# The squared lengths of the delta keys and queries: one float32 matmul replaced by two fp32r matmuls, with GpSimd making the second part

**Profile.** One profiled execution on the slowest core, in us unless ns is written; L12 is line 12 of the kernel. 1 busy time (PEld: TensorE's weight loads), 2 busy tenths in 40 slices (PEclk: granted clock), 3 DMA queues, 4 the chain that ended last, 5 costly groups with the idle time before them and its releaser, 6 DMA issues.

```text
span 1310.1 us, 19372 instructions
## 1 busy us (share of the span) xinstructions
PE 1270.8 (97%) x7551; PEld 816.5 (62%) x7551; DVE 559.9 (43%) x1226; ACT 486.5 (37%) x1066; POOL 115.2 (9%) x167
## 2 busy tenths in 40 slices
PE   8999999999999999999999998999999999999996
PEld 7888588885787877454344433788877554344432
DVE  3325213262676584342222215677485342222224
ACT  3346333472753245212223223663235312223232
POOL 0000000000014321000000000004322000000000
PEclk9999999999999999979999999999999999999999
DMA  9753162322521124749999999221132859999994
GB/s 367 148 178 113 48 267 97 129 100 76 215 97 67 65 98 170 310 169 375 420 421 421 422 415 399 105 100 67 65 129 99 341 216 395 419 421 421 422 421 177
DMA packets 48848, 307.40 MB, mean 235 GB/s; under 512 B 5897, under 2 KB 6409, under 8 KB 16752
## 3 DMA queue, kind: packets, MB, share of 16 engines
q1 hardware_dynamic: 43760, 288.61, 55.8%
q0 software_dynamic: 3200, 8.16, 2.8%
q10 hardware_dynamic: 1792, 9.31, 1.9%
HBM read 301.05 MB, written 8.59 MB: 236 GB/s over the span
## 4 chain that ended last, share of the span: by engine, by line
PE 80%; DVE 12%; ACT 5%; issue 2%; DMA 1%; ACTq 0%; DVEq 0%; SPq 0%
PE ps L1149 22%; PE ps L1838 17%; PE ps L1865 9%; PE ps L1415 4%; PE ps L1189 4%; PE ps L1907 2%; PE ps L1928 2%; PE ps L1117 2%; PE ps L1157 1%; DVE projT L2790 1%; PE ps L1647 1%; DVE small L2789 1%; PE ps L1847 1%; DVE projT L2781 1%; PE ps L1538 1%
## 5 line engine op out<-in xcount | busy, mean ns | idle before, releaser
L1149 PE MATMUL ps<-hT,ring 128*128 128x272 f32 (+1 forms) x1776 | 420.3, 390 | 0.6 <-ACT hT L2025 0.6
L1149 PEld LDWEIGHTS ps<-hT,ring 128*128 128x128 f32 x1776 | 330.3, 190 | 62.7 <-issue 6.6
L1838 PE MATMUL ps<-ring,arena 128*64 128x512 f32 x416 | 139.0, 599 | 0.0
L3155 DVE TENSOR_TENSOR xo<-ps,xo 128x512 fp32r<-128x512 f32 x64 | 42.9, 689 | 100.6 <-ACT xo L2463 100.5
L3276 POOL TENSOR_TENSOR arena<-projT,cst 32x272 f32<-32x272 f32 x104 | 71.5, 687 | 115.8 <-DVE projT L2768 102.7
L1838 PE MATMUL ps<-projT,arena 128*64 128x512 f32 x240 | 80.0, 597 | 0.7 <-issue 0.7
L3146 DVE TENSOR_TENSOR arena<-arena,ps 128x256 f32<-128x256 f32 x32 | 13.5, 421 | 141.7 <-ACT arena L2450 141.2
L1838 PEld LDWEIGHTS ps<-ring,arena 128*64 128x64 f32 x416 | 40.2, 137 | 51.9 <-issue 51.1
L2448 ACT ACTIVATE arena<-ps 128x256 f32<-128x256 f32 x32 | 12.3, 383 | 138.4 <-PE ps L1838 138.4
L1415 PE MATMUL ps<-ring,projT 128*128 128x512 f32 x128 | 56.6, 596 | 0.0
L1189 PE MATMUL ps<-ring,arena 128*128 128x512 f32 x128 | 55.9, 593 | 0.0
(11 more groups left out here) (518 smaller groups left out, 2052.2 us busy)
## 6 DMA issues: line engine op xcount, KB each, us to landing
ring<-experts SPq DMA_DIRECT2D x72, 1024.0 KB, 17.3
ring<-w_in SPq DMA_DIRECT2D x62, 1024.0 KB, 5.1
projT<-experts SPq DMA_DIRECT2D x48, 1024.0 KB, 16.3
arena<-experts SPq DMA_DIRECT2D x22, 1024.0 KB, 12.4
prm<-experts SPq DMA_DIRECT2D x22, 1024.0 KB, 17.1
ring<-w_out SPq DMA_DIRECT2D x16, 1024.0 KB, 4.8
spare<-experts SPq DMA_DIRECT2D x12, 1024.0 KB, 15.0
lent<-experts SPq DMA_DIRECT2D x8, 1024.0 KB, 10.5
```

What stands on the lines that cost most here:

```text
L1149: mm = pe.matmul(ps[:, chunk_bank(blk, l, j), 0:ncols], w[:, j % 2, k, :], hT[:, k, T - ncols:T], start=(k == 0), stop=(k == KC - 1))
L1838: mm = pe.matmul(ps[64 * e:64 * e + 64, 0, :], xg[:, 4 * h + k, i % 2, 64 * e:64 * e + 64], w[e][:, k // 2, 512 * (k % 2):512 * (k % 2) + ...
L3155: v.tensor_tensor(low, ps[:, 4 + half, :], high, ALU.subtract).then_inc(s("pair_rows_copied"), 1)
```

**Old kernel.**

- median of 3 runs: 1310.67 us (1307.9 to 1312.12)
- profiled execution: 1311.87 us, span 1310.1 us
- TensorE (PE) busy: 1270.8 us, 97%
- PE weight loads (PEld) busy: 816.5 us, 62%
- VectorE (DVE) busy: 559.9 us, 43%
- ScalarE (ACT) busy: 486.5 us, 37%
- GpSimd (POOL) busy: 115.2 us, 9%

**Reference program.**

```python
def l2norm(x, eps=1e-6):
    return x * lax.rsqrt(jnp.sum(x * x, -1, keepdims=True) + eps)

def deltanet_group(q, k, v, z, b_logit, a_logit, conv_w, a_log, dt_bias, norm_g):
    qkv = jax.nn.silu(causal_dwconv(jnp.concatenate([q, k, v], -1), conv_w)).astype(F32)
    q, k, v = jnp.split(qkv, [DN_KEY, 2 * DN_KEY], axis=-1)
    q = l2norm(q.reshape(bsz, seq, DN_HEADS, DN_DK))
    k = l2norm(k.reshape(bsz, seq, DN_HEADS, DN_DK))
    ...
    o = chunk_gated_delta_rule(...)
```

**Patch.** ScalarE now writes the square rounded to fp32r (the high part, in the same place as before). GpSimd multiplies the chunk by itself in float32, waits for the high part, and subtracts it (the low part, one buffer for all chunks, so that part c waits for length c - 1). TensorE waits for both parts, then adds two matmuls of fp32r ones with the two parts in the same bank. `counting[:, 1, :]` is a tile of ones in fp32r that was there already.

```diff
--- before.py
+++ after.py
@@ -402,7 +402,10 @@
             return layer_sems[-1]
 
         ring = sb("ring", SLOTS, SLOT)
+        proj_at = -(-nc.sbuf_base // 32) * 32
         projT = sb("projT", N2, T)
+        assert nc.sbuf_base == proj_at + 4 * N2 * T
+        squares_high = nc.alloc_sbuf_tensor_at("squares_high", [P, 8, T], F32R, offset=proj_at + 4 * NK * T)
         res = sb("res", 3, D)
         hT = sb("hT", KC, T)
         prm = sb("prm", max(NP1, NP2))
@@ -791,6 +794,7 @@
         downw, ad = more(ad, SLOT)
         assert ad <= AR - 2 * D
         rtmp, _ = more(ONCE_AT + len(ONCE) * SLOT, T)
+        squares_low = halved("squares_low", ONCE_AT + len(ONCE) * SLOT, T)
 
         odT = projT[:, NK:NK + 4, :]
 
@@ -953,8 +957,14 @@
         upper_made = counted(order, ("keys",))
         made = counted(order, ("keys", "level_q"))
         made_t = counted([step for step in order if step[0] != "level_q" or step != last_level(step[1])], ("lower", "level_q"))
-        pool_made = counted([step for step in order if step[0] != "level_p" or step[2] < masked_levels(step[1])],
-                            ("lower", "level_p", "rope_swapped"))
+        def squared(step):
+
+
+            return step[0] == "silu" and step[1] < 8
+
+        pool_made = counted([step for step in order if squared(step) or step[0] in ("lower", "rope_swapped")
+                             or step[0] == "level_p" and step[2] < masked_levels(step[1])],
+                            ("silu", "lower", "level_p", "rope_swapped"))
         p_made = counted(order, ("level_p",))
         q_made = counted(order, ("level_q",))
         qt_made = counted([step for step in order if step[0] != "level_q" or step != last_level(step[1])], ("level_q",))
@@ -1463,7 +1473,9 @@
 
                         c = step[1]
                         pe.wait_ge(s("conv_squares"), c + 1)
-                        pe.matmul(ps[:, 7, 0:T], ones, projT[:, NK + c, :], start=True, stop=True)\
+                        pe.wait_ge(s("pool_product_ready"), pool_made["silu", c])
+                        pe.matmul(ps[:, 7, 0:T], counting[:, 1, :], squares_high[:, c, :], start=True, stop=False)
+                        pe.matmul(ps[:, 7, 0:T], counting[:, 1, :], squares_low[:, :], start=False, stop=True)\
                             .then_inc(s("seven_written"), 1)
                     elif kind == "key_sum":
 
@@ -2216,7 +2228,7 @@
                     elif kind == "silu" and step[1] < 8:
                         c = step[1]
                         a.wait_ge(s("conv_silu_ready"), c + 1)
-                        L(a.activation(projT[:, NK + c, :], cv[:, c, :], ACT.Square), s("conv_squares"))
+                        L(a.activation(squares_high[:, c, :], cv[:, c, :], ACT.Square), s("conv_squares"))
                     elif kind == "length":
                         x = projT[:, NK + step[1], :]
                         from_seven(step, x, ps[:, 7, 0:T], func=ACT.Ln, bias=eps6)
@@ -3266,6 +3278,16 @@
                 G = Linked(g, s("pool_order"))
                 levl = const("lev_l").rearrange("p (i m) -> p i m", m=HALF)
                 for step in order:
+                    if squared(step):
+
+                        c = step[1]
+                        g.wait_ge(s("conv_silu_ready"), c + 1)
+                        if c:
+                            g.wait_ge(s("seven_written"), seven["length", c - 1])
+                        G(g.tensor_tensor(rtmp, cv[:, c, :], cv[:, c, :], ALU.mult))
+                        g.wait_ge(s("conv_squares"), c + 1)
+                        G(g.tensor_tensor(squares_low[:, :], rtmp, whole(squares_high[:, c, :]), ALU.subtract), s("pool_product_ready"))
+                        continue
                     if step[0] == "rope_swapped":
 
                         i = step[1]
```

**Effect.** Change in run time: +0.31%.

The changed kernel took 1313.67 us (median of 7 runs, 1311.51 to 1315.7) beside 1309.17 us for the kernel before in the same rounds: 4.5 us more, ratio 1.0031, 95% interval 1.0021 to 1.0041. The profiled execution took 1314.61 us, its span is 1312.8 us.

The account below looks back on a forecast made before the run. The prediction took TensorE to bound the kernel; minus 2.0 (saving), plus 2.7 (chunk 0 wait), plus 0.3 (chunk 3), plus 0.6 (VectorE) made about 1.6 us more: 1312.2 us, range 1308.0 to 1316.5 us.

Parts of the forecast that it names:

- the sum: Whole kernel: minus 2.0, plus 2.7, plus 0.3, plus 0.6 us, about 1.6 us more, 0.1%.
- TensorE bounds the kernel where the change acts: Projections: TensorE, busy 97% of the span, runs nearly without a gap, so savings and waits reach the end almost whole.
- The saving: Lengths: two fp32r matmuls replace the old one, saving 0.08 to 0.16 us each, 1.3 to 2.6 us for 16.
- The wait at chunk 0: First length of each layer: TensorE waits 1.2 to 1.5 us longer for GpSimd, 2.4 to 3.0 us in two layers.
- VectorE slower beside GpSimd: Path from keys to lower triangles: VectorE slows beside GpSimd, up to 0.4 us a layer, 0.6 us in total.
- Some tenths at chunk 3: Length of chunk 3: GpSimd's subtraction just fits or costs some tenths of a us, 0.3 us in total.
- The way to the other side: Every chunk: GpSimd slows VectorE and ScalarE, six more lengths a layer wait 0.4 us each, near 1317 us; no separate chance.
- The likeliest outcome named: Whole kernel: time within 0.3% of before, chance 0.73; faster by over 0.3% 0.08, slower by over 0.3% 0.19.

**Why the range held and the sum was too small.**

The measured outcome: 4.5 us slower, of which the traces place 4.2 in one stretch of the two layers, from the first squared chunk to TensorE's first step on the 16-row tile. **The main cause is the lower TensorE clock behind the wait for GpSimd at the first chunk.** TensorE sat idle for 1.65 us there, the granted clock then fell from 2.4 to 1.2 GHz for some 3 us, and the projection chunk behind it took 5.62 instead of 3.94 us (5.23 instead of 3.93 in layer 2). With two dummy matmuls put into that wait, and the length starting nearly as late, the clock stayed at 2.4 GHz, the stretch was shorter than in the changed kernel by 1.74 us in layer 1 and 1.66 in layer 2, and the kernel took 1310.88 us, 1.0011 of the kernel before, where the changed one took 1.0031.

The loss can be taken apart by going from the kernel before to the changed one through three kernels that have a part of the change; each term is the difference of two neighbours in layer 1:

| term | us a layer | from |
|---|---|---|
| shorter matmuls of chunks 1 to 6, with GpSimd at work for them | -0.38 | kernel with the first and the last chunk left as before, against the kernel before |
| GpSimd beside VectorE at the last chunk, 7 | +0.70 | kernel with the first chunk alone left as before, against that one |
| later start of the first length, at full clock | +0.10 | changed kernel with dummy matmuls in the wait, against that one |
| low clock behind the wait | +1.74 | changed kernel, against that one |
| sum | +2.16 | changed kernel, against the kernel before |

The terms are read from one traced execution of each kernel and add up by the way they are made; layer 2 gives -0.36, 0.70, 0.08 and 1.66. The times agree within their intervals, but are too wide by themselves to part terms below 2 us. The split also goes by this order: the later start used up the room that the stretch had, and the low clock found none.

- **"TensorE bounds the kernel where the change acts, so what it saves or waits for there reaches the end almost whole": wrong.** Busy for 97% of the span, TensorE is on the chain that ended last for only 18 of the stretch's 43 us, with three of a layer's eight lengths; ScalarE holds the chain ahead of that, ScalarE and VectorE behind it. At the end of the stretch TensorE waited 0.45 us for VectorE already before the change. A start about 1 us later at the first chunk reached the end with 0.10 us only.
- **The saving, set at 0.08 to 0.16 us a length: too small, and then mostly lost.** The spacing of projection chunks with one length between them shrank by 0.21 us (4.23 to 4.02), which would be 3.4 us for 16 lengths. With the first and the last chunk left as before, the end of the stretch came only 0.38 us a layer sooner: two of the three lengths on the chain saved 0.21 and 0.22 us, and the third lost it to a wait for GpSimd.
- **The wait at chunk 0, set at 1.2 to 1.5 us more: nearly right in size (1.13 us more), wrong in what it costs.** The failing step was to price the wait by its length, 2.4 to 3.0 us for two layers. The lateness by itself cost 0.10 us a layer; the clock, which wasn't in the sum, cost 1.74. The Trainium skill, "TensorE: Matmul & The Clock Gate", section "What's actually happening", says that the throttled clock is the default and that activity releases it; the trace agrees in this much, that the clock was 0.50 some 2 us behind the idle 1.65 us and stayed at 1.00 where the same wait was filled.
- **VectorE slower beside GpSimd, set at 0.3 us a layer: right mechanism, mis-sized.** While GpSimd squared chunk 7, a scaling on VectorE took 0.76 instead of 0.44 us and the four key rows behind it 1.90 instead of 1.51, all on the chain that TensorE then waits for: 0.70 us a layer. GpSimd's two operations alone, on other data and with nobody waiting for them, cost 0.99 us. The Trainium skill, "SBUF — State Buffer", section "Who interferes with whom", says that a VectorE instruction with two inputs in SBUF contends with a GpSimd instruction that reads SBUF; the trace agrees for these two, which have two such inputs.
- **Some tenths at chunk 3: hidden in the changed kernel, but right where TensorE isn't late.** In the changed kernel GpSimd was done at 356.38 us and TensorE came at 357.02, being late already. With the first chunk left as before, GpSimd's subtraction for chunk 3 ends at 355.09 us and length 3 starts at 355.24; it takes from the chain what the shorter matmuls gave there, about 0.3 us.
- **The way to the other side, six more lengths a layer waiting for GpSimd: not there.** In the changed kernel the low part held TensorE up at chunk 0 and, by about 0.2 us and off the chain, at chunk 7 (its length starts 3.67 us after the projection chunk ahead of it, where those of chunks 5 and 6 start after 3.46 and 3.47); at the other six it came in time.

So the time fell inside the range, at 4.5 us of loss instead of 1.6, because the range was wide (1308.0 to 1316.5 us) and not because the sum was right; that is luck. A term was left out (the clock), one was mis-sized (VectorE), the saving was counted for all lengths and reached the end for few, and most of what was charged for the wait was absorbed. The likeliest outcome named, a change within 0.3%, is neither met nor missed: the ratio says 0.31% slower, with an interval of 0.21 to 0.41%.

**What to carry to other kernels.**

Price a new wait on a busy TensorE by what the clock does behind it, not by its length: here 1.65 us idle cost 1.74 us a layer through the clock and 0.10 us as lateness, and two dummy matmuls in the wait took the larger part away. Work handed to an idle GpSimd isn't free while VectorE holds the chain: look which VectorE instructions run beside it, and leave out the chunk whose followers TensorE waits for. A saving on the busiest engine counts only where that engine is on the chain: follow the chain through the stretch and count the instructions that stand on it, here three lengths of eight.

**What the runs showed of the hardware that was not expected.**

- The granted clock fell about 2 us after the wait of 1.65 us in layer 1 and within 1 us of it in layer 2, both times when TensorE was busy again, and stayed at 0.50 for some 3 us; a wait of 0.52 us at the same place, in the other five kernels, never had this sequel.
- A wait of nearly the same length (1.67 us) at the end of the stretch was followed by the low clock in some layers only: in layer 1 of the kernel with the filled wait (3.74 us for a chunk of 2.05), but not in its layer 2, nor in layer 1 of the changed kernel, nor in either layer of the kernel with chunk 0 alone put back. What decides it stays open.
- The time of an execution goes with its clock: of the 35 of the kernel before, the fastest (1304.99 us) has a mean granted clock of 0.997 and the slowest (1313.16 us) one of 0.988. A change of 4 us lies within that scatter, and is seen in the median alone.
- GpSimd's operations on 128x272 float32 were quicker than assumed: 0.64 us for the product and 0.76 us for the subtraction at chunk 0, where 0.8 to 1.0 us each had been taken from other shapes; over the whole run the product took 0.63 to 0.84 us.
- VectorE's instruction with one tile as its input slowed too: the TENSOR_SCALAR ahead of chunk 1 took 0.84 us beside GpSimd's product at chunk 0, and 0.36 us in the kernel before.
